# Two transformer blocks on one core: modulation rows folded while narrow, index heads read in place, gate evictions moved up, loads around the forget product taken apart

**Profile.** One profiled execution on the slowest core, in us unless ns is written; L12 is line 12 of the kernel. 1 busy time (PEld: TensorE's weight loads), 2 busy tenths in 40 slices (PEclk: granted clock), 3 DMA queues, 4 the chain that ended last, 5 costly groups with the idle time before them and its releaser, 6 DMA issues.

```text
span 2275.1 us, 24595 instructions
## 1 busy us (share of the span) xinstructions
PE 2189.5 (96%) x10387; PEld 1817.7 (80%) x10387; DVE 1445.4 (64%) x1396; ACT 1013.7 (45%) x994; POOL 22.6 (1%) x36
## 2 busy tenths in 40 slices
PE   8999989999999999989999999978999999999997
PEld 8778878777888777767888988867888888888886
DVE  5778656875766757776875676487545544545645
ACT  5443663333345733343454456543434433443442
POOL 0100000000000000000000000010000000000000
PEclk9999999999999999999999999998999999999999
DMA  8867637674986538658863334465656655755753
GB/s 290 309 223 270 232 146 298 242 265 176 343 301 229 202 132 335 230 216 308 325 235 106 127 102 166 140 259 184 223 185 215 245 187 202 247 190 194 259 186 128
DMA packets 73693, 503.52 MB, mean 221 GB/s; under 512 B 8880, under 2 KB 9328, under 8 KB 16240
## 3 DMA queue, kind: packets, MB, share of 16 engines
q1 hardware_dynamic: 73296, 501.86, 60.9%
q10 hardware_dynamic: 288, 0.10, 0.0%
HBM read 497.68 MB, written 4.24 MB: 221 GB/s over the span
## 4 chain that ended last, share of the span: by engine, by line
PE 87%; DVE 7%; ACT 4%; DMA 1%; issue 1%; SPq 0%; POOL 0%; DVEq 0%; POOLq 0%; ACTq 0%
PE products L2228 65%; PE products L2239 11%; DVE w_low L1374 2%; ACT w_high L806 2%; PE aside L2528 1%; PE transposed L2646 1%; PE transposed L2302 1%; DVE raw L1388 1%; PE transposed L2374 1%; DMA raw<-in_w_c_f 1%; PE aside L2374 1%; DMA raw<-in_w_b_out 0%; PE transposed L2346 0%; PE products L2589 0%; PE aside L2633 0%
## 5 line engine op out<-in xcount | busy, mean ns | idle before, releaser
L1374 DVE TENSOR_TENSOR w_low<-raw,w_high 128x2048 fp32r<-128x2048 f32 (+3 forms) x360 | 799.5, 2223 | 649.5 <-ACT w_high L806 649.1
L806 ACT ACTIVATE w_high<-raw 128x2048 fp32r<-128x2048 f32 (+3 forms) x360 | 668.9, 1859 | 920.0 <-PE products L2228 812.5
L2228 PE MATMUL products<-w_high,x_high 128*128 128x512 f32 (+2 forms) x1888 | 731.7, 388 | 18.6 <-DVE w_low L1374 13.2
L2228 PE MATMUL products<-w_high,x_low 128*128 128x512 f32 (+2 forms) x1888 | 723.7, 383 | 0.0
L2228 PE MATMUL products<-w_low,x_high 128*128 128x512 f32 (+2 forms) x1888 | 723.5, 383 | 0.0
L2228 PEld LDWEIGHTS products<-w_high,x_high 128*128 128x128 f32 x1888 | 357.0, 189 | 87.9 <-issue 18.0
L2228 PEld LDWEIGHTS products<-w_high,x_low 128*128 128x128 f32 x1888 | 356.8, 189 | 68.6
L2228 PEld LDWEIGHTS products<-w_low,x_high 128*128 128x128 f32 x1888 | 357.0, 189 | 67.8 <-issue 1.7
L1388 DVE SCALAR_TENSOR_TENSOR raw<-raw,cond_row 128x2048 f32<-128x2048 f32 x96 | 219.5, 2286 | 0.0
L2228 PE MATMUL products<-w_high,u_high 128*128 128x512 f32 x512 | 200.0, 391 | 0.0
L2228 PE MATMUL products<-w_high,u_low 128*128 128x512 f32 x512 | 199.3, 389 | 0.0
(11 more groups left out here) (398 smaller groups left out, 1508.0 us busy)
## 6 DMA issues: line engine op xcount, KB each, us to landing
raw<-in_w_mlp SPq DMA_DIRECT2D x128, 1024.0 KB, 4.9
raw<-in_w_mod SPq DMA_DIRECT2D x96, 1024.0 KB, 5.0
raw<-in_w_ple SPq DMA_DIRECT2D x32, 1024.0 KB, 6.3
raw<-in_w_a_qkv SPq DMA_DIRECT2D x24, 1024.0 KB, 5.8
raw<-in_w_b_kvq SPq DMA_DIRECT2D x24, 1024.0 KB, 6.7
raw<-in_w_a_gate SPq DMA_DIRECT2D x16, 1024.0 KB, 5.8
raw<-in_w_a_out SPq DMA_DIRECT2D x16, 1024.0 KB, 6.7
raw<-in_w_b_gate SPq DMA_DIRECT2D x16, 1024.0 KB, 6.0
```

The lines of the kernel that those rows point to most:

```text
L806: act.activation(m.hi[:, slot(st, u, j), 0:n], m.raw[:, RAW_SLOT[at], 0:n], ACT.Copy).then_inc(m.s_w_high, 1)
L1374: dve.tensor_tensor(m.lo[:, r, 0:n], m.raw[:, RAW_SLOT[at], 0:n], m.hi[:, r, 0:n].bitcast(F32), ALU.subtract).then_inc(m.s_raw_used, 1)
L2228: ins = pe.matmul(bank, x[:, x0 + kk, a], wt[(slice(None),) + w], start=first and kk == 0 and n == 0, stop=last and kk == st.kq - 1 and n ...
```

**Old kernel.**

| | before |
|---|---|
| median of three runs | 2278.25 us (2274.63 to 2278.83) |
| profiled execution, own time | 2276.86 us |
| its span in the trace | 2275.1 us |
| granted TensorE clock, mean | 0.988 |
| PE busy | 2189.5 us, 96% |
| DVE busy | 1445.4 us, 64% |
| ACT busy | 1013.7 us, 45% |
| POOL busy | 22.6 us, 1% |
| moved by DMA | 503.52 MB, 221 GB/s |

**Reference program.**

```python
mod = cond @ w_mod + b_mod                       # 6 rows of 2048 numbers
shift_a, scale_a, gate_a, shift_m, scale_m, gate_m = split(mod, 6)
h = rmsnorm(x, pre_mix_g) * (1.0 + scale_a) + shift_a
...                                              # h @ w_in: latent attention, gated recurrence (f, q, i, g)
x = x + gate_a * rmsnorm(mix, post_mix_g)
h = rmsnorm(x, pre_mlp_g) * (1.0 + scale_m) + shift_m
y = square(relu(h @ w_up)) @ w_down
x = x + gate_m * rmsnorm(y, post_mlp_g)
```

**Patch.** Seven things are done together.

1. The gain of a norm is multiplied into its modulation row while that row is still 16 partitions of 128 numbers, with 1 added first where the row is a scale. Three broadcast rows of gains or scales are no longer loaded, and the wide products on VectorE and GpSimd and a wide addition on ScalarE go. Two small VectorE instructions and one fill are added for each of three parts, and four small loads.
2. TensorE reads the index heads and VectorE the index weights where the projection left them; GpSimd's copies go.
3. In the two attention blocks the last eviction of the gate product stands ahead of the last exponentials (first block) and of the last logarithms (second block), and one conversion of an output weight stands later.
4. The span constants of the recurrence are loaded ahead of the residual's store, and the two bound rows are brought behind two different units of the forget product.
5. In all paired products, a finished unit is taken out of PSUM behind the third quarter of the next unit, not behind its fourth.
6. The bounds' subtraction and sigmoid are done one direction at a time.
7. The last part's bias rows are loaded later.

```diff
@@ sync_program
     def c_rows():
         sp.wait_ge(m.s_y_ready, 20)
-        bring(m.c_g1[:], rows(d.pre_mix_g, D), m.s_rows2_landed)
         sp.wait_ge(m.s_mod_stored, 32)
+        bring(m.c_g1[:], rows(m.mod_d[D:2 * D], D), m.s_rows2_landed)
         bring(m.c_sh[:], rows(m.mod_d[0:D], D), m.s_rows2_landed)
-        bring(m.c_sc[:], rows(m.mod_d[D:2 * D], D), m.s_rows2_landed)
     gemm("ple1", c_rows)
+    sp.wait_ge(m.s_ple_full, 8)
+    for dr in range(2):
+        bring(m.h_md_in[dr][:], d.spans[...], m.s_h_md_landed)
     sp.wait_ge(m.s_x4_ready, 4)
     bring(m.res_d.rearrange(tokens, p=P), m.res[:], m.s_res_stored)
...
-            if (name, u) == ("c_f", 1):
+            if name == "c_f" and u in (1, 2):
                 sp.wait_ge(m.s_w_used, 4 * PLAN["c_f"].g0 + 8)
-                for dr in range(2):
-                    bring(m.h_md_in[dr][:], d.spans[...], m.s_h_md_landed)
-                for dr, lb in enumerate((d.lb_f, d.lb_b)):
-                    for slot in range(2):
-                        bring(m.h_l0[:, dr, slot, :], rows(lb[slot], 1024), m.s_h_rows)
+                dr, lb = u - 1, (d.lb_f, d.lb_b)[u - 1]
+                for slot in range(2):
+                    bring(m.h_l0[:, dr, slot, :], rows(lb[slot], 1024), m.s_h_rows)
...
-        bring(m.x_ga[:], rows(m.mod_d[2 * D:3 * D], D), m.s_gain_rows_landed)
-        bring(m.x_pg[:], rows(d.post_mix_g, D), m.s_gain_rows_landed)
-        bring(m.x_g1[:], rows(d.pre_mlp_g, D), m.s_gain_rows_landed)
-        bring(m.x_sc[:], rows(m.mod_d[4 * D:5 * D], D), m.s_gain_rows_landed)
+        bring(m.x_pg[:], rows(m.mod_d[2 * D:3 * D], D), m.s_gain_rows_landed)
+        bring(m.x_g1[:], rows(m.mod_d[4 * D:5 * D], D), m.s_gain_rows_landed)
@@ pool_program
-    lane.loop(4, {}, index_pair)
...
-    nc.gpsimd.tensor_tensor(m.x_pg[:], m.x_pg[:], m.x_ga[:], ALU.mult).then_inc(m.s_x_gains, 1)
-    pool.wait_ge(m.s_x_scale, 1)
-    nc.gpsimd.tensor_tensor(m.x_g1[:], m.x_g1[:], m.x_sc[:], ALU.mult).then_inc(m.s_x_gains, 1)
@@ scalar_program, vector_program: gemm (the same for low_unit)
         def turn(i):
-            high_unit(name, 2 * i + 1, aside=by(2 * i))
+            high_unit(name, 2 * i + 1, range(3), by(2 * i))
             take(st, i, 0)
-            high_unit(name, 2 * i + 2, aside=by(2 * i + 1))
+            high_unit(name, 2 * i + 1, [3], by(2 * i))
+            high_unit(name, 2 * i + 2, range(3), by(2 * i + 1))
             take(st, i, 1)
+            high_unit(name, 2 * i + 2, [3], by(2 * i + 1))
@@ scalar_program, first attention block
-        if b >= A_DOTS_AT + 4 and (b - A_DOTS_AT) % 2 == 0:
+        if b >= A_DOTS_AT + 4 and (b - A_DOTS_AT) % 2 == 0 and b < A_DOTS_AT + 10:
             exps((b - A_DOTS_AT) // 2 - 2)
     gemm("a_gate", keep(m.pa, 3072, ACT.Silu), late=2, aside=a_scores_aside)
-    high_unit("a_out", 0, [2])
     probs_copied(0)
+    exps(3)
     probs_copied(1)
     probs_copied(2)
+    high_unit("a_out", 0, [2])
@@ scalar_program, second attention block
-        if b == 14:
-            logs((2, 3))
     gemm("b_gate", keep(m.pb, 3072, ACT.Silu), late=2, aside=softplus_aside)
-    high_unit("b_out", 0, [2])
+    logs((2, 3))
     weights(0)
     weights(1)
+    high_unit("b_out", 0, [2])
@@ scalar_program, ahead of the last large product
-    act.activation(m.x_sc[:], m.x_sc[:], ACT.Identity, bias=1.0).then_inc(m.s_x_scale, 1)
@@ vector_program: mod_rows
-        dve.tensor_tensor(m.modr[0:n, :], m.u[0:n, 0, 0:P], m.brow[0:n, :], ALU.add).then_inc(m.s_mod_row, 1)
+        lane.link(dve.tensor_tensor(m.modr[0:n, :], m.u[0:n, 0, 0:P], m.brow[0:n, :], ALU.add))
+        plus = m.const[0:n, C_PLUS + part - 1:C_PLUS + part] if part < 3 else 0.0
+        lane.link(stt(m.modr[0:n, :], m.modr[0:n, :], plus, m.grow[0:n, :], ALU.add, ALU.mult))
+        dve.memset(m.grow[:], 1.0).then_inc(m.s_mod_row, 1)
@@ vector_program: embed; ahead of the last large product
-                lane.did(stt(m.c_g1[:], m.c_sc[:], 1.0, m.c_g1[:], ALU.add, ALU.mult))
-    dve.wait_ge(m.s_x_gains, 1)
+    dve.wait_ge(m.s_gain_rows_landed, 32)
@@ vector_program: the second attention block's end
     less_later(0)
+    less_later(1)
     softplus(2)
     softplus(3)
-    low_unit("b_out", 0, [2])
-    less_later(1)
...
+    low_unit("b_out", 0, [2])
     group_low(1, m.s_b_xh, m.s_b_done)
@@ tensor_program: index_aside
-            pe.wait_ge(m.s_a_iq, 2 * t + 2)
-            pieces(lambda rb: m.t[:, 0, P * rb:P * rb + P], lambda rb: m.a_iqs[:, t % 2, rb], RB, m.s_a_iqt)
+            pieces(lambda rb: m.t[:, 0, P * rb:P * rb + P], lambda rb: m.pa[:, rb, 5120 + P * t:5120 + P * t + P], RB, m.s_a_iqt)
```

More of the change, by code:

```diff
@@ L62 @@
 C_IDENT, C_ONES, C_TRI, C_LATE, C_GE, C_ROT = 0, 128, 256, 384, 512, 640
-NCONST = C_ROT
+C_PLUS = C_ROT
+NCONST = C_PLUS + 2
 STAGES = [
@@ L305, in memory @@
     m.m_krd = sb("m_k_rope_rows", [P, RB, P])
+    m.grow = nc.alloc_sbuf_tensor_at("mod_gain_rows", [64, P], F32, offset=nc.lookup_mloc(m.m_krd).addr)
     m.cs = sb("cos_sin", [P, 2, RB, NROT])
@@ L330, in memory @@
     m.a_rope = at("a_rope", 2192, [P, 2, 20 * 2 * ROT_A])
-    m.a_iqs = at("a_index_q", 2192, [P, 2, RB, P])
     m.a_iqt = at("a_index_q_t", 2704, [P, 2, T])
-    m.a_iws = at("a_index_w", 16544, [P, 2, RB, 2])
     m.a_rl = at("a_index_relu", 16552, [P, 2, 2, 384])
@@ L355, in memory @@
     m.c_g1 = at("c_row_gain", 4096, [P, D])
-    m.c_sc = at("c_row_scale", 6144, [P, D])
     m.c_sh = at("c_row_shift", 15360, [P, D])
@@ L404, in memory @@
     m.mix = at("mix", 4096, [P, RB, D])
-    m.x_ga = at("x_row_gate", 8192, [P, D])
     m.x_pg = at("x_row_post", 10240, [P, D])
     m.x_g1 = at("x_row_gain", 12288, [P, D])
-    m.x_sc = at("x_row_scale", 14336, [P, D])
     m.x_sh = at("x_row_shift", 16384, [P, D])
@@ L413, in memory @@
     m.ur = at("u_rows", 16384, [P, 2, RB, 512])
-    m.z_gm = at_raw("z_row_gate", 2048 * RAW_LAST[0][1], [P, D])
-    m.z_pg = at_raw("z_row_post", 2048 * RAW_LAST[1][1], [P, D])
+    m.z_pg = at_raw("z_row_post", 2048 * RAW_LAST[0][1], [P, D])
     m.g = ps("products", [P, 4, 512])
@@ L441, in memory @@
     m.s_gain_rows_landed = sem("gain_rows_landed")
-    m.s_x_scale = sem("x_scale")
-    m.s_x_gains = sem("x_gains")
+    m.s_gain_ones = sem("mod_gain_ones")
     m.s_ple_landed = sem("ple_landed")
@@ L471, in memory @@
     m.s_a_k_copied = sem("a_k_copied")
-    m.s_a_iq = sem("a_iq")
     m.s_a_iqt = sem("a_iqt")
@@ L581, in gemm_turns, with mod_gains @@
     tail(n - 1)
+def mod_gains(d, first):
+    if first == 0:
+        return [(KT, d.pre_mix_g)]
+    if first == MODS_FIRST:
+        return [(0, d.post_mix_g), (2 * KT, d.pre_mlp_g)]
+    return [(0, d.post_mlp_g)]
 def rows(ap, n):
@@ L698, in c_rows @@
         sp.wait_ge(m.s_y_ready, 20)
-        bring(m.c_g1[:], rows(d.pre_mix_g, D), m.s_rows2_landed)
         sp.wait_ge(m.s_mod_stored, 32)
+        bring(m.c_g1[:], rows(m.mod_d[D:2 * D], D), m.s_rows2_landed)
         bring(m.c_sh[:], rows(m.mod_d[0:D], D), m.s_rows2_landed)
-        bring(m.c_sc[:], rows(m.mod_d[D:2 * D], D), m.s_rows2_landed)
     gemm("ple1", c_rows)
+    sp.wait_ge(m.s_ple_full, 8)
+    for dr in range(2):
+        bring(m.h_md_in[dr][:], d.spans[:, 9 * P * dr:9 * P * (dr + 1)].rearrange("p (b c) -> p b c", b=9), m.s_h_md_landed)
     sp.wait_ge(m.s_x4_ready, 4)
@@ L710, in unit_by_unit @@
             load_unit(name, u)
-            if (name, u) == ("c_f", 1):
+            if name == "c_f" and u in (1, 2):
                 sp.wait_ge(m.s_w_used, 4 * PLAN["c_f"].g0 + 8)
-                for dr in range(2):
-                    bring(m.h_md_in[dr][:], d.spans[:, 9 * P * dr:9 * P * (dr + 1)].rearrange("p (b c) -> p b c", b=9), m.s_h_md_landed)
-                for dr, lb in enumerate((d.lb_f, d.lb_b)):
-                    for slot in range(2):
-                        bring(m.h_l0[:, dr, slot, :], rows(lb[slot], 1024), m.s_h_rows)
+                dr, lb = u - 1, (d.lb_f, d.lb_b)[u - 1]
+                for slot in range(2):
+                    bring(m.h_l0[:, dr, slot, :], rows(lb[slot], 1024), m.s_h_rows)
     for name in ("c_f", "c_hq", "c_hi", "c_mla", "c_hg", "uq", "ukv"):
@@ L748, in sync_program @@
     sp.wait_ge(m.s_mod_stored, 64)
-    bring(m.z_gm[:], rows(m.mod_d[5 * D:6 * D], D), m.s_rows2_landed)
-    sp.wait_ge(m.s_raw_used, RAW_LAST[1][0] + 5)
-    bring(m.z_pg[:], rows(d.post_mlp_g, D), m.s_rows2_landed)
+    bring(m.z_pg[:], rows(m.mod_d[5 * D:6 * D], D), m.s_rows2_landed)
     for c in range(4):
@@ L762, in pool_program @@
     credits = [(m.s_raw_used, 4), (m.s_w_used, 4), (m.s_mod_stored, 16),
-               (m.s_m_done, 2), (m.s_a_idx_done, 2), (m.s_ple_free, 1)]
+               (m.s_m_done, 2), (m.s_ple_free, 1)]
     credits += [(s, 1) for s in m.s_g_free + m.s_t_free]
@@ L785, in pool_program @@
         nc.gpsimd.tensor_copy(m.h_md[:, dr], m.h_md_in[dr][:]).then_inc(m.s_h_md, 1)
-    pool.wait_ge(m.s_gain_rows_landed, 64)
```

(65 more changed lines are left out.)

**Effect.** New time over old: 0.9912, so faster.

| | before | after |
|---|---|---|
| median, measured beside each other | 2276.44 us | 2257.11 us (2251.7 to 2257.9) |
| ratio after to before | | 0.9912, 95% interval 0.9889 to 0.9935 |
| span of the profiled execution | 2275.1 us | 2256.1 us |
| PE busy | 2189.5 us | 2185.9 us |
| span without PE's busy time | 85.6 us | 70.2 us |

The account below looks back on a forecast made before the run. TensorE was taken to bound the kernel, busy 2189.5 of 2275.1 us. Gains of 3.7 + 4 + 1.8 + 3.5 + 3 = 16 us, less 2 us of possible costs, gave 2264 us, between 2257 and 2272.

Parts of the forecast that it names:

- only what shortens its idle 85.6 us, or adds to them, moves the end: Whole kernel: TensorE is busy 2189.5 of 2275.1 us with unchanged large products, so only its idle time counts.
- Index heads, read in place: Index heads: TensorE reads the projection itself, so its three waits for GpSimd's copies go, 3.7 us.
- Gate evictions moved up: Last gate evictions: no exponentials or logarithms ahead, so waits of 3.0 and 2.5 us shrink, 4 of 5.5 us counted.
- Earlier taking of finished units: Units taken out of PSUM earlier: frees banks that TensorE does not wait for, so worth nothing by itself.
- Gain row folded while narrow: VectorE's chain: the wide product of gain and scale, 2.20 us, goes, and the 1.8 us wait behind it.
- Forget product: Forget product: with 1 MB instead of 3.2 MB ahead of a weight quarter, some 3.5 us of TensorE's wait goes.
- No GpSimd beside VectorE ahead of the last product: Ahead of the last large product: two VectorE multiplications take 5.46 us beside GpSimd; without it 3 us come back.
- Costs of 2 us: Set against the gains: the new narrow instructions and late bounds may cost 2 us.
- The way to a slower kernel: Second bound row in the forget product and late fourth-quarter conversions each starve TensorE of weights: about 2285 us, chance 0.05.

**Why the prediction was right in direction and too small.**

Forecast: 2264 us, 14 us faster, from 16 us of waits less 2 us of costs. Measured: 2257.11 us beside 2276.44, 19.3 us faster, at the very edge of the range of 2257 to 2272 us. In the traces the span fell by 19.0 us: TensorE's idle time by 15.4, where 14 were forecast, and its busy time by 3.6, where nothing was.

The main cause is that waits on TensorE's path at five places went or shrank, and with them some of the time that TensorE spent at half clock behind them: idle time fell from 85.6 to 70.2 us, and the busy time of the same 10387 matmuls from 2189.5 to 2185.9 us.

- **Failed: "only what shortens its idle 85.6 us, or adds to them, moves the end".** The busy time counts too; the forecast put its change at nothing, and it was 3.6 us. In the end of the second attention block some 306 matmul records took 64.86 us before and 62.83 after, at a mean granted clock of 0.95 and 0.97; idle time fell by only 1.0 us there, and the stretch became 3.0 us shorter. In the forget product a removed wait of 3.4 us (4.4 to 1.0) was worth 4.9: the 35.5 us behind it had run at 0.95 of full speed, then ran at 1.00. With the span constants and both bound rows loaded together again the wait, the 0.95 and the 4.9 us all came back. Such falls come and go, too: one start of a product took 1.5 us less busy time behind equal waits. The Trainium skill, "TensorE: Matmul & The Clock Gate", Part 1, says that the number of matmuls that run at the low clock differs from run to run of one kernel; the traces agree, as the end of the first attention block took 53.8 to 56.8 us, at granted clocks of 1.00 to 0.94, in four kernels with the same code and the same waits there. So part of the 3.6 us is chance.
- **Index heads, read in place, forecast 3.7 us: right**, 3.9 by the trace, 3.7 of it idle time. The copies were not put back to test it, but the stretch kept its 64.4 us with the products taken late again and with the loads put together again.
- **Gate evictions moved up, forecast 4 of 5.5 us: too large in waits, too small in time.** TensorE's idle time in the two blocks' ends fell by 2.2 and 1.0 us, 3.2 in all, since it now waits 1.5 us more for the second block's scores and 0.6 us more for the first block's probabilities. The two ends still became 5.3 us shorter, because the second one's busy time fell by 2.0 us with the clock.
- **Earlier taking of finished units, "worth nothing by itself": wrong as argued.** The argument looked only at when banks come free for the next unit. But ScalarE works in the program's order: a product taken earlier lets the exponentials and logarithms behind it start earlier, by 1.4 and 0.9 us in the traces. With the gate evictions put last again and the early takes kept, TensorE waited 1.6 us for each; with the takes late as well, 3.0 and 2.5 us as before (2263.56 us, ratio 0.9953). With the gate evictions moved, the takes add nothing there; elsewhere they bring the waits for the residual from 5.6 to 4.7 us.
- **Gain row folded while narrow, 1.8 us: right**, 1.78 by the trace, all of it idle time. The wide product was not put back to test it, but the stretch kept its 67.46 us in the same two kernels.
- **Forget product, 3.5 us: right as a wait**, 3.4 by the trace. The stretch gave 4.9 us, the rest of it from the clock; in the five other kernels with the same loads it was 3.8 to 7.5 us shorter than before.
- **No GpSimd beside VectorE ahead of the last product, 3 us: right**, 2.96. One such multiplication put back, overlapping for 2.1 us, lengthened VectorE's two from 2.36 to 4.31 us and the stretch from 37.85 to 39.28. The Trainium skill, "GPSIMD Engine Reference", section 8, says that GpSimd shares its SBUF interfaces with VectorE, in contention with instructions that have two SBUF inputs; the trace agrees: in the same run the addition from PSUM kept its 1.22 us and the one-input statistics their 1.29 us.
- **Costs of 2 us: near by accident.** The forecast named small instructions and late bounds. What came was the same sharing in a new place: the span constants land early, GpSimd casts them for 2.24 us beside the norm ahead of the forget product, and two VectorE instructions of 0.16 us took 0.47 and 1.06 us. The stretch ahead of the forget product grew by 2.0 us, but only 0.8 of that is idle time; the rest is busy time at a lower clock. With the casts held back it was 1.8 us shorter; in two other kernels with the same long instructions and the full clock it was 1.1 us shorter too.

The way to a slower kernel, a second bound row starving the forget product, did not come: TensorE's waits for low weights there are 1.0 us in all. What the bounds' smaller steps and the later bias rows did by themselves was not tested.

**What to carry to other kernels.**

Where TensorE bounds a kernel, price a wait by the idle time that really goes, new waits behind it included, and then look at the granted clock: here 3.0 to 3.7 us of idle time removed at one place gave 3.0 to 4.9 us. A load moved earlier also moves what it triggers: see which engine takes up the data and beside whom it then runs. Two changes of order on the same engine can each do part of the same work, so undo both before crediting either.

**What the runs showed of the hardware.**

VectorE instructions of one number per partition are not safe beside GpSimd: 0.16 us became 0.47 and 1.06 us, the second ending with GpSimd's cast, while an aggregation of 0.26 us just before them, started during the same casts, kept its length. What such an instruction lost was nearly the time that GpSimd still had to run: a multiplication of 1.22 us took 4.33 us with 3.2 us of GpSimd left, and 3.18 us with 2.1 us left. And one kernel's executions differ by the clock: the four after took 2251.7 us at a mean granted clock of 0.993 and 2257.9 at 0.989, so that effects of 2 us are read from stretches of the traces and not from whole times.
